# A decoder layer with 64 routed experts: four light steps at the end, and the last step's rows summed by a one-hot matmul

### What is the reference?

```python
scores = sigmoid(xf @ w_router)                      # 512 x 64; 8 experts per token are chosen
w = scores[chosen] / sum(scores[chosen]) * 2.5
def body(acc, blk):                                  # tokens of one expert, weights, expert
    tok, wt, e = blk
    h = xf[tok]
    y = (silu(h @ w_gate[e]) * (h @ w_up[e])) @ w_down[e]
    return acc.at[tok].add(y * wt[:, None])
routed = scan(body, zeros)
shared = (silu(xf @ ws_gate) * (xf @ ws_up)) @ ws_down
x = layer_norm(ALPHA * x + routed + shared, ln3_g, ln3_b)
```

### What was edited?

The order of the last 11 steps' kinds changes; their number, and the number of heavy and light ones, does not. The last pair becomes a piece of its own behind the loop, the loop holds the two light steps before it, and overflow is counted in blocks of 64 rows. The very last step writes no scatter: its rows (`ysb`) are multiplied by a one-hot matrix (`hotT`) into PSUM, one [128, 1024] block for each 128 tokens, and added to the read-back sum.

```diff
-MORE = ["L", "H"] * 4 + ["L"]
-KINDS = ["H"] * FIXED + TURN * TURNS + MORE + ["H", "H"]
-LAST = len(KINDS) - 2
+MORE = ["L"] + ["H"] * 6
+KINDS = ["H"] * FIXED + TURN * TURNS + MORE + ["L"] * 4
+LAST = len(KINDS) - 4
+FINAL = LAST + 2
-EXTRA = 43
+EXTRA = 60
+LOOPED = 4
...
@@ SyncE, behind the loop over the pair (LAST, LAST + 1)
+        for b in range(2):
+            final = [NE - LOOPED + 2 * b + h for h in range(2)]
+            both = [sp.value_load(...) for h in range(2)]
+            for i, e in zip(final, both):
+                if i - SLOTS < NE - 2 * LOOPED:
+                    sp.wait_ge(h_done, STEP_OF[i - SLOTS] + 1)
+                else:
+                    sp.wait_ge(late_up_free, n_last * LOOPED + (i - SLOTS - (NE - 2 * LOOPED) + 1))
+                load_up(i, e)
+            for i, e in zip(final, both):
...
+                load_down(i, e)
-        sp.wait_ge(y_done, STEP_OF[NE - 6] + 1)
+        sp.wait_ge(late_down_free, n_last * LOOPED + LOOPED)
         for k, w in enumerate(("g", "b")):
...
         for t in range(TT):
-            sp.dma_start(xres[:, t, :], sum_dram[t * P:(t + 1) * P, :]).then_inc(sum_in[t], 16)
+            sp.dma_start(xsum[:, t, :], sum_dram[t * P:(t + 1) * P, :]).then_inc(sum_in[t], 16)
             sp.dma_start(xadd[:, t, :], sum_dram[T + t * P:T + (t + 1) * P, :]).then_inc(sum_in[t], 16)
@@ GpSimd, behind the loop
-        for b in range(2):
-            pool.wait_ge(gathered[b], n_last * 16 + 16 * ((LAST + 3 - b) // 2))
+        rows_out(Step(LAST, n_last, 2, FINAL))
@@ TensorE
         with pe.Fori(0, n_last) as j:
-            one_step("H", Step(LAST, j, 2), None, None)
-            one_step("H", Step(LAST + 1, j, 2), "H", Step(LAST, j, 2))
-            last_down("H", Step(LAST + 1, j, 2))
+            one_step("L", Step(LAST, j, 2), None, None)
+            one_step("L", Step(LAST + 1, j, 2), "L", Step(LAST, j, 2))
+            last_down("L", Step(LAST + 1, j, 2))
+        f0, f1 = (Step(LAST + b, n_last, 2, FINAL + b) for b in range(2))
+        final_up(f0)
+        pe.wait_ge(gathered[f1.parity], f1.at(8, 16 - 8 * f1.parity))
+        rows_T(f1.parity).then_inc(xgT_done, 1)
+        final_T(f0)
+        last_down("L", f0)
+        final_up(f1)
+        final_T(f1)
+        last_down("L", f1)
+        pe.wait_ge(hotT_ready, 1)
+        for t in range(TT):
+            for m in range(2):
+                if t == 0:
+                    pe.wait_ge(last_y, m + 1)
+                last = mm((tp, sp_, pp, op)[t][m][:, :], hotT[:, t * P:(t + 1) * P], ysb[f1.parity][:, m * 512:(m + 1) * 512],
+                          start=True, stop=True)
+            last.then_inc(comb_done, 1)
@@ ScalarE scales both halves of the last step's rows
+        for m in range(2):
+            nc.scalar.activation(ysb[f1.parity][:, m * 512:(m + 1) * 512], op[m][:, :], ACT.Copy, scale=wcur[f1.parity][:, 0:1])\
+                .then_inc(last_y, 1)
@@ VectorE, building the list of steps: about seven small operations more
+        link(V.tensor_scalar(final, rank, float(NE - LOOPED), -FAR, ALU.is_lt, ALU.mult))
+        link(V.scalar_tensor_tensor(out=final, in0=rank, scalar=-float(NE - LOOPED), in1=final, op0=ALU.add, op1=ALU.add))
...
@@ VectorE, at the end
+        link(V.tensor_tensor(gfl[:, :], smid[f1.parity][:, 0:1], toff[:, :], ALU.subtract))
+        for t in range(TT):
+            ins = V.tensor_scalar(hotT[:, t * P:(t + 1) * P], mcon[:, :], float(t * P), gfl[:, 0:1], ALU.add, ALU.is_equal)
...
+        def both_halves(t):
+            dve.wait_ge(sum_in[t], 32)
+            V.tensor_tensor(xsum[:, t, :], xsum[:, t, :], xadd[:, t, :], ALU.add).then_inc(both_added, 1)
         def add_halves(t):
-            x = xres[:, t, :]
-            dve.wait_ge(sum_in[t], 32)
-            link(V.scalar_tensor_tensor(out=x, in0=x, scalar=1.0, in1=xadd[:, t, :], op0=ALU.mult, op1=ALU.add,
+            x = xsum[:, t, :]
+            dve.wait_ge(both_added, t + 1)
+            dve.wait_ge(comb_done, t + 1)
+            two = lambda v: v.rearrange("p (b n) -> p b n", b=2)
+            link(V.scalar_tensor_tensor(out=two(x), in0=two(x), scalar=1.0, in1=(tp2, sp2, pp2, op2)[t], op0=ALU.mult, op1=ALU.add,
                                         accum_out=rsum[:, 0, t:t + 1]))
...
+        both_halves(0)
+        both_halves(1)
         dve.wait_ge(ln_in[2], 32)
         for t in range(TT):
             add_halves(t)
+            if t + 2 < TT:
+                both_halves(t + 2)
             if t >= 1:
                 scale_rows(t - 1)
```

More of the change, by code:

```diff
@@ L55 @@
 TURNS = 3
-MORE = ["L", "H"] * 4 + ["L"]
-KINDS = ["H"] * FIXED + TURN * TURNS + MORE + ["H", "H"]
-LAST = len(KINDS) - 2
+MORE = ["L"] + ["H"] * 6
+KINDS = ["H"] * FIXED + TURN * TURNS + MORE + ["L"] * 4
+LAST = len(KINDS) - 4
+FINAL = LAST + 2
 SINGLES = FIXED + len(TURN) * TURNS
-EXTRA = 43
-ITEMS = 2 * (len(KINDS) + EXTRA)
-MAX_LAST = 1 + (EXTRA - 2) // 2
+EXTRA = 60
+ITEMS = 2 * FINAL + EXTRA
+MAX_LAST = EXTRA // 4
+LOOPED = 4
 def sequence():
@@ L97 @@
 NC_R = R_PL + HALF
-NQ = 2 * len(KINDS)
+NQ = 2 * FINAL
 S_KEY, S_EXP, S_RANK, S_OFF, S_COL = 0, 64, 192, 192 + NQ, 192 + 2 * NQ
-NC_S = S_COL + 8
+NC_S = S_COL + 12
 def constants():
@@ L136, in constants @@
     q[:NE, S_EXP:S_EXP + P] = e[:, None]
-    for step, half, rank in PLACES:
+    for step, half, rank in PLACES[:NE - LOOPED]:
         for h in ((0, 1) if KINDS[step] == "H" else (half,)):
@@ L142, in constants @@
     q[:, S_COL + 1] = np.where(p >= HALF, T, 0)
-    q[:, S_COL + 2:S_COL + 6] = P * np.arange(4)[None, :]
+    q[:, S_COL + 2:S_COL + 10] = HALF * np.arange(8)[None, :]
     return {"c_first": a, "c_cmp": b, "c_decay": decay.reshape(P, -1).astype(np.float32), "c_route": r, "c_steps": q}
@@ L218, with __init__ @@
 class Step:
-    def __init__(self, number, j=None, stride=0):
+    def __init__(self, number, j=None, stride=0, shown=None):
         self.number, self.j, self.stride = number, j, stride
         self.parity = number % 2
+        self.shown = number if shown is None else shown
     def at(self, times=1, more=0):
@@ L234, in place @@
     def place(self, half=0):
-        return place(self.number, half)
+        return place(self.shown, half)
     def uses(self, slot_place):
         n = 16 * (slot_place // SLOTS + 1)
+        if self.shown >= FINAL:
+            return (n - 16, 16) if slot_place - SLOTS >= NE - 2 * LOOPED else (n, 0)
         if self.j is None:
@@ L333, in build @@
     col = at("col", [P, 16], F32, O_C + 13 * KB + 256)
[L336 to L339, removed]
+    last_of = at("last_of", [P, EXTRA], F32, O_C + 13 * KB + 512)
+    GU_AT, DN_AT = (64, 0, 112, 16, 48, 128, 96), (80, 88, 160, 40, 32, 144, 152)
+    gu = [at(f"wgu{b}", [P, 2, KD, FF], F32, o * KB) for b, o in enumerate(GU_AT)]
+    wdown = [at(f"wdown{b}", [P, 2, D], F32, o * KB) for b, o in enumerate(DN_AT)]
+    spare = [i % SLOTS for i in range(NE - 2 * LOOPED + 1, NE - LOOPED)]
+    xsum, xadd = (at(name, [P, TT, D], F32, GU_AT[b] * KB) for name, b in zip(("xsum", "xadd"), spare))
+    hotT = at("hotT", [P, T], F32, GU_AT[spare[2]] * KB)
+    lng3 = at("lng3", [P, 2, D], F32, DN_AT[spare[0]] * KB)
     ysb = [at(f"ysb{b}", [P, D], F32, O_D + (8 + 4 * b) * KB) for b in range(2)]
@@ L396, in pair @@
         return banks[:, :].rearrange("p (b n) -> p b n", b=2), [banks[:, 512 * b:512 * b + 512] for b in range(2)]
-    (pp2, pp), (tp2, tp), (sp2, sp_), (_, op) = pair("proj"), pair("tran"), pair("score"), pair("outp")
+    (pp2, pp), (tp2, tp), (sp2, sp_), (op2, op) = pair("proj"), pair("tran"), pair("score"), pair("outp")
     att_banks, att_pairs = sp_ + pp, [sp2, pp2]
@@ L448, in build @@
     late_up_free, late_down_free = sem("late_up_free"), sem("late_down_free")
+    hotT_ready, last_y, both_added, comb_done = (sem(n) for n in ("hotT_ready", "last_y", "both_added", "comb_done"))
     sum_in = [sem(f"sum_in{t}") for t in range(TT)]
@@ L580, in _ @@
         load_up(6, e)
-        for i in range(SLOTS, NE - 2):
+        for i in range(SLOTS, NE - 2 * LOOPED):
             e = item(i)
@@ L589, in _ @@
             for b in range(2):
[L590 to L596, removed]
-        sp.wait_ge(y_done, STEP_OF[NE - 6] + 1)
+                both = [sp.value_load(itabi[0:1, DS(j * 4 + (2 * (LAST + b) + h), 1)], min_val=0, max_val=NE - 1)
+                        for h in range(2)]
+                for h, e in enumerate(both):
+                    sp.wait_ge(late_up_free, j * LOOPED + (2 * b + h + 1))
+                    sp.sem_inc(sp_turn, 1)
+                    load_up(NE - 2 * LOOPED + 2 * b + h, e)
+                for h, e in enumerate(both):
+                    sp.wait_ge(late_down_free, j * LOOPED + (2 * b + h + 1))
+                    sp.sem_inc(sp_turn, 1)
+                    load_down(NE - 2 * LOOPED + 2 * b + h, e)
+        for b in range(2):
+            final = [NE - LOOPED + 2 * b + h for h in range(2)]
```

(149 more changed lines are left out.)

### What does the profiler show before the change?

The page is one execution under the profiler, slowest core; times in us unless marked ns, Lnnn a source line. Parts: engine busy times, 40 slices in busy tenths (PEclk is TensorE's granted clock), DMA queues, the critical chain, the costliest instruction groups (busy, mean ns, idle before and its releaser), DMA issues.

```text
span 1310.4 us, 14143 instructions
## 1 busy us (share of the span) xinstructions
PE 1208.4 (92%) x4800; PEld 609.5 (47%) x4800; DVE 427.7 (33%) x1378; ACT 271.2 (21%) x618; POOL 141.9 (11%) x125
## 2 busy tenths in 40 slices
PE   7999999999999999999999999999898898989990
PEld 3444556765544445445545444444344343434440
DVE  4210433256633101237542333323323222222225
ACT  2111123336620102312201111111111111111112
POOL 1000000000000000000012222212212111211120
PEclk9999999999999999999999999999999998999995
DMA  9211121630000625123388999999999999999925
GB/s 349 77 65 35 65 104 64 225 129 2 2 1 1 235 94 226 64 109 126 140 326 315 326 344 387 391 385 392 395 395 392 399 390 401 390 401 397 344 45 205
DMA packets 72225, 299.08 MB, mean 228 GB/s; under 512 B 10432, under 2 KB 17728, under 8 KB 47456
## 3 DMA queue, kind: packets, MB, share of 16 engines
q1 hardware_dynamic: 55664, 255.09, 49.1%
q0 software_dynamic: 16496, 43.21, 12.2%
HBM read 282.00 MB, written 33.03 MB: 240 GB/s over the span
## 4 chain that ended last, share of the span: by engine, by line
PE 80%; DMA 6%; DVE 4%; issue 4%; SPq 3%; ACT 3%; DVEq 0%; POOLq 0%; ACTq 0%
PE proj L1184 21%; PE proj L759 13%; PE outp L1192 11%; PE proj L992 4%; PE proj L1015 4%; PE proj L1059 3%; PE tran L1168 3%; DMA wgu<-in_w_up 3%; PE proj L862 2%; PE proj L1081 2%; PE proj L872 2%; SPq L520 2%; PE tran L729 2%; DMA xg<-x_rows,gidx 1%; PE tran L935 1%
## 5 line engine op out<-in xcount | busy, mean ns | idle before, releaser
L1184 PE MATMUL proj<-wgu,xgT 128*64 128x512 f32 (+1 forms) x1024 | 342.6, 617 | 29.6 <-issue 24.9
L1184 PEld LDWEIGHTS proj<-wgu,xgT 128*64 128x64 f32 (+1 forms) x1024 | 132.6, 167 | 206.9 <-issue 203.7
L759 PE MATMUL proj<-ring,xT 128*128 128x512 f32 (+1 forms) x448 | 186.6, 572 | 3.8 <-DMA ring<-in_w_in 3.0
L1192 PE MATMUL outp<-wdown,eactT 128*64 128x512 f32 (+1 forms) x512 | 171.8, 599 | 2.4 <-ACT eactT L1562 1.3
L759 PEld LDWEIGHTS proj<-ring,xT 128*128 128x128 f32 x448 | 84.5, 193 | 92.0 <-issue 85.0
L2075 DVE TENSOR_TENSOR eact<-egate,proj 128x256 f32<-128x256 f32 x47 | 19.8, 421 | 251.9 <-ACT egate L1556 248.1
L1192 PEld LDWEIGHTS outp<-wdown,eactT 128*64 128x64 f32 (+1 forms) x512 | 62.1, 163 | 77.8 <-issue 74.5
L651 POOL DMA_INDIRECT xg<-x_rows,gidx x49 | 50.8, 1038 | 376.3 <-DVE snext L1973 191.3
L657 POOL DMA_INDIRECT sum_rows<-ysb,scur x47 | 74.8, 1593 | 153.9 <-DVE ysb L2063 68.6
L1556 ACT ACTIVATE egate<-proj 128x256 f32<-128x256 f32 x47 | 18.1, 384 | 334.5 <-PE proj L1184 334.5
L2063 DVE TENSOR_SCALAR ysb<-outp,wcur 128x512 f32<-128x512 f32 x47 | 35.3, 751 | 120.0 <-PE outp L1192 120.0
(11 more groups left out here) (295 smaller groups left out, 1181.7 us busy)
## 6 DMA issues: line engine op xcount, KB each, us to landing
wgu<-in_w_gate SPq DMA_DIRECT2D x64, 1024.0 KB, 19.9
wgu<-in_w_up SPq DMA_DIRECT2D x64, 1024.0 KB, 31.9
wdown<-in_w_down SPq DMA_DIRECT2D x64, 1024.0 KB, 31.3
ring<-in_w_in SPq DMA_DIRECT2D x5, 2048.0 KB, 16.1
ring<-in_w_xkv SPq DMA_DIRECT2D x4, 2048.0 KB, 8.2
ring<-in_w_out SPq DMA_DIRECT2D x2, 2048.0 KB, 14.0
ring<-in_w_xq SPq DMA_DIRECT2D x2, 2048.0 KB, 12.6
ring<-in_w_xo SPq DMA_DIRECT2D x2, 2048.0 KB, 8.0
```

Of the source, the lines that this page charges most:

```text
L759: last = mm(pp[b][:, 0:W_COLS[c]], xT[:, k, t * P:(t + 1) * P], w[:, k, :], start=(k == 0), stop=(k == KD - 1))
L1184: last = mm(hps[rows, :], xgT[:, k, rows], gu[i % SLOTS][:, :, k, :], start=(k == 0), stop=(k == KD - 1))
L1192: last = mm(yps[m][rows, :], eactT[:, k, rows], wdown[i % SLOTS][:, k, m * 512:(m + 1) * 512], start=(k == 0), stop=(k == 1))
```

### How long did it take before?

| what | value |
| --- | --- |
| time, median of 3 runs | 1312.7 us (1310.74 to 1316.57) |
| the profiled execution, its own time | 1312.34 us |
| its span in the profile | 1310.4 us |
| busy: TensorE matmul (PE) | 1208.4 us, 92% |
| busy: VectorE (DVE), ScalarE (ACT), GpSimd (POOL) | 427.7, 271.2, 141.9 us |
| moved by DMA | 299.08 MB, mean 228 GB/s |
| gate and up matmuls, L1184 | 1024, 342.6 us busy |
| down matmuls, L1192 | 512, 171.8 us busy |
| scatters, L657 | 47, 74.8 us busy on GpSimd |

### What was predicted before the run?

From 1123.90 us, full-rate weight streaming with TensorE waits, then the scatters and read back ahead of the norm, were taken as the bounds. 24 us sooner norm, less 5 additions and 1 list building, gives 18 us: 1295 us, range 1285 to 1306.

### Did it help?

Run time went down by 0.96%.

The changed kernel takes 1299.95 us (median of 6 runs, 1298.85 to 1305.19) against 1312.86 us before (6 runs). The ratio is 0.9904, with a 95% interval of 0.9883 to 0.9926, so it is 12.9 us faster.

What follows compares the result with a forecast made beforehand.

Steps and rivals of the forecast that it cites:

- Light steps cost TensorE no more than heavy ones, and six heavy steps in a row go without a wait: Up parts: 7.09 us for two experts, 6.87 for one; steps about 12 us; light steps last lets TensorE work without waits.
- The last down part ends near 1266 instead of 1277, 10 us sooner: TensorE's tail from 1124: eleven 12 us steps plus drains end at about 1266, old end near 1277; gives about 10 us.
- The last weights land by 1245: End of weight stream: last load, released by the first looped light step, should land by 1245, ahead of use at 1254.
- The norm starts near 1270, 24 us sooner: Behind the last steps: down part ends near 1254, read back lands near 1269, normalization starts near 1270 instead of 1293.71.
- 3 to 4 us for each drained pipeline: TensorE's last eleven steps: 3 to 4 us added to the 12 us steps for each drained pipeline.
- Four more additions in the norm cost 5 us: Normalization: four more vector additions of about 1.2 us, VectorE working almost without a gap, cost 5 us.
- Longer list building costs 1 us: Ahead of the steps: longer list building costs about 1 us.
- The strongest way to the other side, a stream that stops in the heavy run: Last steps: slots free late, stream stops, four light steps wait, 17 us each; 1315 us; slower by over 0.5% 0.04.

### Why the prediction came true in its direction, and missed over a quarter of its size

The main cause of the 12.9 us is the new order. With it alone, and the last step's rows still scattered, the kernel took 1305.7 us against 1311.9, and TensorE's last down part ended 9.5 us sooner, counted from the first heavy step of the new run of six. With the one-hot sum alone, in the old order, the kernel took 1313.1 us against 1311.3: nothing. The sum pays only on top of the order, where the changed kernel comes to 1299.95.

How the order gains its 9.5 us: the old kernel alternated light and heavy steps, and behind its first heavy step of this stretch TensorE waited four times for weights ahead of a light step, 10.1 us together. Three up parts behind these waits took 8.7 to 8.8 us instead of 7.1, at a granted clock of 0.50 to 0.53, 5.0 us more. In the changed kernel six heavy steps run without a wait, and the four light steps behind them find their weights landed. The last weights land no sooner (1257 instead of 1254.5); what is shorter is the work that TensorE still has behind them, 13.2 us instead of 23.5.

- *Light steps cost TensorE no more than heavy ones, and six heavy steps in a row go without a wait.* Right. Up parts of 7.0 us for two experts and 6.9 us for one, and heavy steps at 11.6 to 12.0 us, while the DMA share stayed at 1.02 to 1.03 from 1140 to 1230. The light steps before had waited for weights (3.75, 2.08, 1.05 and 3.23 us), each serving two experts in the time of one.
- *The last down part ends near 1266 instead of 1277, 10 us sooner.* Nearly right: 1270.07 instead of 1278.09; with the later start of the tail in this profile (1.4 us) taken off, 9.4 us.
- *The last weights land by 1245.* Wrong: the last up load landed at 1252, the last down load at 1257. In the old kernel the load issued at 1221.66 had itself landed only at 1254.5, 32.9 us later. In the new one the last down load waited for the first looped step's down part and was issued only at 1239.9. It did no harm because TensorE was late as well: the up load came 5 us ahead of its use, which is luck. That margin is thin: with the pair loop and its drains left out, TensorE got there sooner, waited 5.2 and 2.5 us for weights that landed at 1237.1 and 1254.0, and the kernel took 1305.2 us.
- *The norm starts near 1270, 24 us sooner.* This is the step that failed. The first addition ran at 1273.61, 17.3 us sooner. There were three errors.
  - The first was in reading: the old row at 1293.71 is the second of four tiles, and the first had started at 1290.86, so 2.9 us of the 24 never were there.
  - The second was the time of TensorE. The down part of the third light step, behind which the last scatter leaves, was put at 1254 and ended at 1257.4. TensorE stood 3.7 us for the gather of that step's rows, which was issued only once the first looped step had numbered them and took 10.92 us; the forecast had nothing for it but 3 to 4 us for each drained pipeline. The granted clock then fell to 0.50 for over four us, so the transposes took 1.97 us and the down part 5.40, where they took 1.16 and 3.61 in a kernel with the wait filled with needless transposes. Filling that wait kept the clock at 1.00, brought the first scatter forward by 2.5 us of tail and the first addition by 3.3.
  - The third was the price of the scatters. The two ahead of the last one took 10.61 and 8.28 us beside the weights still landing, not the 4.88 us that was read from a quiet stretch, and the last had to wait for them: it left at 1262.42, 5.0 us behind its down part, where 2.0 us pass if nothing is in the way. With 5.5 MB of the last loads left out they took 6.0 and 5.5 us, and the first addition came 5.0 us sooner. This third error hardly shows in the total: from that down part to the norm the forecast allowed 16 us, about 4 us more than the old kernel's own rows add up to (2.0 from the down part to the scatter, 4.9 for it, 5.2 to the first addition), and it took 16.2. That is luck. So the first two errors make up 6.3 of the 6.7 us that were missed.
- *Four more additions in the norm cost 5 us.* Right: 4 x 1.22 = 4.9 us, and 5.8 us in all. The first tile's norm also waits until the second tile is read back and added (1.34 us idle).
- *Longer list building costs 1 us.* Too large, it seems. From the routing result to the first transposes it is 20.1 us instead of 18.0 (648.19 to 668.27, 650.09 to 668.12), but 1.7 of these 2.05 us are eight matmuls in between that took 5.24 us instead of 3.54, at a granted clock of 0.50 between 652 and 654 us instead of 1.00. That is not the list: with the old list and the one-hot sum alone they were slow too, and with the new list and the filled wait they were not, and there the stretch took 18.4 us. So the list costs about 0.3 us there. At step 36 the changed kernel was 1.4 us later than the old one, but profiles of kernels with the same code there differ by more.
- *The strongest way to the other side, a stream that stops in the heavy run.* It did not happen: the DMA share stayed at 1.02 or more until 1230, and none of the four light steps waited for weights.

Why the sum needs the order, or rather the final pair that comes with it: the read back waits for the scatter of the step before the last. In the old order that step's down part runs behind the last up part, so its scatter left at 1279.09 in the kernel with the sum alone, and the sum saved 6.1 us and cost 5.9. In the changed kernel the last pair is drained in between, and the scatter leaves at 1262.42, even ahead of the last down part. The kernel without any drain shows the same from the other side: its scatter left at 1268.07. With only this down part put back ahead of the last up part, the first addition came 6.2 us sooner in the trace; the times (1302.3 and 1305.2 us) agree in sign, with overlapping intervals.

What stays open: the times give the sum 5.7 us on top of the order, the tails of the two traces 2.6. Another 2.3 us of the difference between those two profiles arose in the light step ahead of the heavy ones, where the code is the same: with the order alone its up part stood behind a wait of 4.17 us instead of 1.33 and took 9.87 us instead of 7.09. No run here tells whether that is chance.

The clock's part in this agrees with the Trainium skill, "TensorE: Matmul & The Clock Gate", section "HAM oscillation — how this bites in real kernels", by which a wait for DMA lowers the clock for the work behind it: here 3.7 us of wait, then a granted clock of 0.50. That a scatter is slow beside the weight loads agrees with "DMA: Bandwidth & Descriptors" of the Trainium skill, section "Issuing engines are not separate DMA queues", by which DMAs of all issuing engines share the same 16 DMA engines: here 10.61 us for a scatter beside the weight loads, 6.0 us with most of the last ones left out, and 4.88 us in the old kernel without any.

### What carries over to other kernels?

Where a transfer stands at the very end, ask what its predecessor in the queue waits for: taking the last scatter away was worth nothing until the one before it could leave ahead of the last matmuls. Put the steps that keep the compute engine busy longest per byte where the stream has to catch up, and the ones that use up the most weights per unit of time at the end. But check when the last load lands before tightening further: without the drains TensorE only came to wait for weights instead. Price a DMA by rows from a stretch that is as busy as the one it will run in, and check that the row taken as the start of a stage is its first.

### What was not expected of the hardware?

- A scatter with addition of 128 rows of 4 KB took 4.88 us in a quiet stretch, and 10.61 and 8.28 us beside the end of the weight stream. The bytes moved do not tell which: the core moved 242 GB/s during the first of these and 69 during the second, and in the full stream of nearly 400 GB/s two scatters before them took 8.9 and 10.2 us. With most of the last weight loads left out a scatter took 5.5 us while the core moved 200 GB/s.
- A wait of 3.7 us cost TensorE another 2.6 us, since it was followed by work at a granted clock of 0.50: 7.37 us for the transposes and the down part, against 4.77 us where 28 needless transposes, 3.3 us of work, stood in the wait. In the old kernel waits of 3.75, 2.08 and 3.23 us were each followed by an up part of 8.7 to 8.8 us instead of 7.1, and one of 1.05 us was not.
- The last up load took 32.5 us from issue to landing, though only two weight loads were issued behind it, about as long as those in the full stream (30.4 to 36.4 us): the loads ahead of it set the time. The very last load, issued 20 us later, took 17.0 us.
